# A fifth buffer for the w_ada stream, and first products on TensorE for six chunks in place of eight

## The chip, the cores and the metric

The kernel runs as one program on the eight cores of one Trainium2 chip. Each core computes one block of 128 rows of the output and, for itself, all it needs of the rows before. The metric is device time in microseconds (us) of the slowest core.

## The reference, cut to what matters

```python
cond = jax.nn.silu(c)
mod = cond @ w_ada[l] + b_ada[l]                    # c: 1 x 2048, w_ada: 2048 x 6144, float32
shift, scale, gate = jnp.split(mod, 3, axis=-1)
h = (_layernorm_noaffine(x) * (1.0 + scale[:, None]) + shift[:, None])   # x: 1024 x 2048
proj = h @ w_in[l]                                  # w_in: 2048 x 7168
...                                                 # retention and HGRN2 heads, gates
y = mixed @ w_out[l]
z = ALPHA * x + gate[:, None] * y
x = _layernorm_noaffine(z) * ln_w[l] + ln_b[l]
```

This case is about the first four lines: shift and scale are 4096 of the columns of cond @ w_ada, 32 MB of weights that every core reads for itself and multiplies by one vector.

## The kernel before

**Layout.** x comes in eight tiles x_in[t] of 128 rows by 2048, in the memory where h_hi lies later. DVE takes moments and normalises each tile, TensorE turns it (turn_x, L710) through the PSUM tensor main, ScalarE copies it to lnx_t. Then h is made of lnx_t, 16 tiles of 128 features by 1024 rows: for each k ScalarE applies scale and shift (L1146) and writes the high part h_hi (L1148), DVE the low part h_lo (L1615, low_h). The projections are sums of three products of high and low parts.

**Chunks of w_ada.** The 2048 rows are 16 blocks of 128; the columns for shift and scale go in eight column steps j. A chunk i holds 4 blocks of rows and 512 columns of step j = i // 4, 1 MB, as two DMAs of 512 KB, into ada_in[i % ABUFS]. There are 32 chunks. ABUFS is 4. DVE multiplies a block by a column of cond and adds it to one of two accumulators ada_sum[j % 2] (ada_add, L1553): the first two of a step by TENSOR_SCALAR (L1563), the rest by SCALAR_TENSOR_TENSOR (L1567). For the first PE_CHUNKS = 8 chunks DVE does 3 of 4 blocks, and TensorE the fourth by four small matmuls into aux (mod_product). mod_sums(j) on TensorE sums the accumulators over the partitions into the same columns of aux; mod_columns(j) on DVE adds the bias and frees h tiles 2j and 2j + 1 for ScalarE (mod_ready).

**SP's queue.** All large loads are issued by SP, in order: x, then for each j the chunks 4j to 4j + 3, then two ring loads of w_in (256 KB each, steps "all" and "early"). A chunk waits until the chunk ABUFS before it is used, by DVE and, for the first PE_CHUNKS, by TensorE:

```python
if i >= ABUFS:
    sp.wait_ge(ada_used, dve_products(i - ABUFS))
    if i - ABUFS < PE_CHUNKS:
        sp.wait_ge(ada_pe_used, i - ABUFS + 1)
```

**TensorE's order** in this stage: eight turn_x, mod_product 0 to 3, mod_sums(0), mod_product 4 and 5, all_step(0, 0), mod_product 6 and 7, mod_sums(1), early_step(0); then for each kp all_step(0, kp), mod_sums(kp + 1), early_step(kp). mod_product(4) waits for mod_columns(0). all_step(0, kp) needs h tiles 2kp and 2kp + 1 and is 24 matmuls of 512 columns; early_step(kp) is 42 of 256.

**DVE's order:** moments and norms of x, chunks 0 to 3 (make_bounds after chunk 0), then for each j: ada_add(4j), mod_columns(j - 1), ada_add(4j + 1), a low part of the ring, h_lo, ada_add(4j + 2), h_lo, ada_add(4j + 3). POOL makes the low part of each early load (L2153). After the last step DVE reads the early banks (read_early, L1659), and the kernel goes on with the units of projection, then retention states, then w_out.

Of the kernel before, what the change touches and what calls it, by code (L numbers as in the profile page):

```python
# [25 lines left out]
P = 128  # L26
T, D = 1024, 2048
NT, NK = T // P, D // P
# [12 lines left out]
STEPS = 8  # L41
RING = 8
OUT_RING = 25
ABUFS = 4
SMALLS_AFTER = 5
XSLOTS = 3
E_SLOTS = 12
# [86 lines left out]
AT_STEP = [(u, n) for u, (kind, _, _, _) in enumerate(UNIT) for n in range(NK if kind == "g" else STEPS)]  # L134
START_SPLITS = 2 * STEPS + 6

PE_CHUNKS = 8


def on_dve(i):  # L140

    return 3 if i < PE_CHUNKS else 4


def dve_products(i):

    return 4 * (i + 1) - min(i + 1, PE_CHUNKS)

# [138 lines left out]
def hymba_layer(nc, x, c, positions, core_tab, w_ada, b_ada, w_in, lb_logits, hg_norm_w, w_out, ln_w, ln_b, out):  # L287
# [6 lines left out]
    def place(name, at, shape, dt=F32):  # L294
        size = (int(np.prod(shape[1:])) * (1 if dt == U8 else 4) + 31) // 32 * 32
        assert start + at + size <= nc.sbuf_usable_end, (name, start + at + size - nc.sbuf_usable_end)
        return nc.alloc_sbuf_tensor_at(name, list(shape), dt, offset=start + at), at + size

    KB = 1024
# [77 lines left out]
    A0 = at  # L377
# [21 lines left out]
    def k_dec_of(n):  # L399
# [43 lines left out]
    hg_at, at = place("hg_at", at, [P, 2, P])  # L443

    ada_in = [place(f"ada_in{i}", A0 + i * 8 * KB, [P, 4, 512])[0] for i in range(ABUFS)]
    ada_sum = [[place(f"ada_sum{i}{j}", A0 + ABUFS * 8 * KB + (2 * i + j) * 2 * KB, [P, 512])[0] for j in range(2)]
               for i in range(2)]
    smalls = place("smalls", A0 + (ABUFS + 1) * 8 * KB, [P, P])[0]
    k_of = (v_buf, k_late)

    main = nc.alloc_psum_tensor("main", [P, 4, 512], F32)
# [7 lines left out]
    def sem(name):  # L459
        return ctx.enter_context(nc.semaphore(name))  # L460
# [3 lines left out]
    x_loaded = [sem(f"x_loaded{i}") for i in range(NT)]  # L464
    ada_loaded = [sem(f"ada_loaded{i}") for i in range(ABUFS)]
    set_up, x_stats, x_normed, x_turned, x_placed = (
        sem("set_up"), sem("x_stats"), sem("x_normed"), sem("x_turned"), sem("x_placed"))
# [117 lines left out]
    def _(sp):  # L585
        def ada(i):
# [5 lines that stand above are left out]
# [112 lines left out]
    def _(pe):  # L704
        def mm(*a, **k):
            return nc.tensor.matmul(*a, skip_group_check=True, **k)  # L706
# [13 lines left out]
        def mod_product(i):  # L720

            j, part = i // 4, i % 4
            if i == 0:
                pe.wait_ge(smalls_placed, 1)
                pe.wait_ge(cond_ready, 1)
            elif part == 0:
                pe.wait_ge(mod_ready, j)
            pe.wait_ge(ada_loaded[i % ABUFS], 32 * (i // ABUFS + 1))
            k = 4 * part + 3
            for c in range(4):  # L730
                last = mm(aux[:, W + 4 * j + c:W + 4 * j + c + 1], ada_in[i % ABUFS][:, 3, c * P:(c + 1) * P],
                          cond[:, k:k + 1], start=(i == 0 and c == 0), stop=False)
            last.then_inc(ada_pe_used, 1)

        def mod_sums(j):

            pe.wait_ge(ada_used, dve_products(4 * j + 3))
            if j:
                pe.wait_ge(mod_ready, j)
            for c in range(4):  # L740
                for part in range(2):
                    last = mm(aux[:, W + 4 * j + c:W + 4 * j + c + 1], ada_sum[j % 2][part][:, c * P:(c + 1) * P],
                              ones[:, 0:1], start=False, stop=(part == 1))
            last.then_inc(mod_done, 1)
# [274 lines left out]
                side(job, i)  # L1019

        all_step(0, 0)
        mod_product(6)
        mod_product(7)
        mod_sums(1)
        early_step(0)
        for kp in range(1, STEPS - 1):
# [494 lines left out]
    def _(dve):  # L1521
# [31 lines left out]
        def ada_add(i):  # L1553
            dve.wait_ge(ada_loaded[i % ABUFS], 32 * (i // ABUFS + 1))
            if i % 4 == 0 and i >= 8:
                dve.wait_ge(mod_done, i // 4 - 1)
            first = dve_products(4 * (i // 4) - 1) if i >= 4 else 0
            for kk in range(on_dve(i)):
                w, c_k = ada_in[i % ABUFS][:, kk, :], cond[:, 4 * (i % 4) + kk:4 * (i % 4) + kk + 1]
                no = (dve_products(i - 1) if i else 0) + kk  # L1560
                acc = ada_sum[(i // 4) % 2][(no - first) % 2][:]
                if no - first < 2:
                    ts(acc, w, c_k, None, ALU.mult).then_inc(ada_used, 1)  # L1563
                else:

                    dve.wait_ge(ada_used, no - 1)
                    stt(out=acc, in0=w, scalar=c_k, in1=acc, op0=ALU.mult, op1=ALU.add).then_inc(ada_used, 1)  # L1567
# [32 lines left out]
        def split_lo(steps):  # L1600
            for step in steps:
                if step[0] != "gate" and LO_NO[step][0] == "dve":
                    w_lo(step)

        def mod_columns(j):
            dve.wait_ge(mod_done, j + 1)
            sums = aux[:, W + 4 * j:W + 4 * j + 4]
            js = slice(2 * j, 2 * j + 2)
            tt(shift_t[:, js], sums[:, 0:2], ada_bias[:, js], ALU.add)
            stt(out=scale1_t[:, js], in0=sums[:, 2:4], scalar=1.0, in1=ada_bias[:, 16 + 2 * j:18 + 2 * j],  # L1610
                op0=ALU.add, op1=ALU.add).then_inc(mod_ready, 1)

        def low_h(k):
            dve.wait_ge(h_made, k + 1)
            tt(h_lo[:, k, :], lnx_t[:, k, :], h_hi[:, k, :].bitcast(F32), ALU.subtract).then_inc(h_ready, 1)  # L1615

        for j in range(1, NK // 2):
            ada_add(4 * j)
            mod_columns(j - 1)
            for part in (1, 2):  # L1620
                ada_add(4 * j + part)
                split_lo(RING_STEPS[2 * j - 3 + part:2 * j - 2 + part])
                low_h(2 * j - 3 + part)
            ada_add(4 * j + 3)
# [327 lines left out]
        for n_at, (u, n) in enumerate(AT_STEP):  # L1952
# [8 lines left out]
            if u and n == 0:  # L1961
                if UNIT[u - 1][0] == "hi":

                    i = UNIT[u - 1][1]
# [64 lines left out]
    def _(pool):  # L2029
# [128 lines left out]
        for u, (kind, i, _, _) in enumerate(UNIT):  # L2158
            if u in LO_POOL_UNITS:
                for kp in range(OWN_LO_ON_POOL - 1, STEPS, OWN_LO_ON_POOL):  # L2160
                    pool_lo(("own", u, kp))
            if kind in ("hq", "hi"):
                decay_keys(i)
                level_products(i)
            elif (kind, i) == ("rk", 0):
                make_angles()
                load_decays()
            elif (kind, i) == ("rk", 1):
                rotate_keys(0)
                rotate_queries(0)  # L2170
                weight_keys()
                centre(0)
                centre(1)
            elif (kind, i) == ("rg", 2):
                rotate_keys(1)
                rotate_queries(1)
            elif kind == "g":
                for k in range(NK):
                    if k and k + 2 < NK:
                        centre(k + 2)  # L2180
                    if k == 2:
                        pool.wait_ge(own_done, OWN_NO[OWN_NAME["own", LAST_OWN]])
                        pool.dma_start(x_own[:], x_t[:, NPRE, :]).then_inc(late_in, 16)
                    for step in SPLITS_AT[u, k]:
                        if LO_NO[step][0] == "pool":
                            pool_lo(step)
# [33 lines left out]
```

## Time and profile before

| | |
|---|---|
| median of 3 runs | 901.86 us (894.8 to 903.57) |
| profiled execution, its own time | 892.6 us |
| its span, core 1, the slowest | 890.8 us |
| spans of the eight cores | 883.0 to 890.8 us |
| TensorE busy in the span | 821.0 us (92%) |
| DVE busy in the span | 557.3 us (63%) |
| moved by DMA | 149.27 MB, mean 168 GB/s |

The rows further down are of core 1 unless they say otherwise. Rows of busy time by stretch have: the stretch and its length; busy us of TensorE (PE), its weight loads (PEld), DVE, ScalarE (ACT) and POOL, with instructions in brackets; the clock granted to TensorE as a share of full speed; the busy share of the 16 DMA engines; and GB/s. Rows in order of time have start, duration, engine, line, operation, output and inputs, shapes, how many of a kind are merged, and in square brackets the idle time before and what ended it. SPq is SP's issue of a DMA. Rows of waits have: who waits for whom, total us, times, longest. TensorE's and ScalarE's own lines are often those of a helper: L706 is every matmul, so the tiles tell them apart (aux<-vecs,ada_in is mod_product).

### The profile page before, as it was taken

The page shows a single profiled execution, that of the slowest core. Times are in us where ns is not written, and L with a number is a line of the kernel's source. Part 1 is how long each engine was busy: PE and PEld are TensorE (multiplying, and loading weights), DVE is VectorE, ACT ScalarE, POOL GpSimd, SP SyncE. Part 2 cuts the span into 40 slices and gives each one's busy share as a digit, 9 for nine tenths or more (in the row PEclk, how much of TensorE's full clock was granted, in tenths as well). Part 3 has the DMA queues.
Part 4 walks back from the last instruction along what each step waited for, and adds up shares of the span by engine and source line. Part 5 has one row for each costly group of instructions (what it writes and reads, how often), then busy time and mean ns, then how long its engine had stood idle before and what let it go on. Part 6 is the DMA issues. An engine that isn't in the chain of part 4 may idle for free. (4 is left out here: it accounts for less than half of the span.)

```text
span 890.8 us, 13632 instructions; the slowest of 8 cores (883.0 to 890.8 us)
## 1 busy us (share of the span) xinstructions
PE 821.0 (92%) x5361; PEld 748.2 (84%) x5361; DVE 557.3 (63%) x900; ACT 392.4 (44%) x656; POOL 173.7 (19%) x191
## 2 busy tenths in 40 slices
PE   2579888898999999999999999999999999999993
PEld 2468776797889998899988999999999888888782
DVE  5977788655853664425543256444737767874788
ACT  2633243368325631246322363224436655653672
POOL 0000101100600240001400015062501532320241
PEclk9958989899999999999999999999999999999998
DMA  8988999636544442533323433335338365552894
GB/s 283 309 230 258 283 280 296 209 94 181 150 132 120 151 132 73 158 115 118 121 82 122 128 108 118 120 123 156 121 97 255 121 190 164 169 157 72 234 307 166
DMA packets 129135, 149.27 MB, mean 168 GB/s; under 512 B 7960, under 2 KB 106608, under 8 KB 127664
## 3 DMA queue, kind: packets, MB, share of 16 engines
q1 hardware_dynamic: 128128, 146.99, 54.4%
q0 software_dynamic: 224, 1.31, 0.5%
q8 instruction: 42, 0.69, 0.3%
q10 hardware_dynamic: 720, 0.10, 0.1%
q14 instruction: 21, 0.17, 0.1%
HBM read 147.33 MB, written 1.05 MB: 167 GB/s over the span
## 5 line engine op out<-in xcount | busy, mean ns | idle before, releaser
L1598 DVE TENSOR_TENSOR w_low<-w_raw,w_high 128x512 fp32r<-128x512 f32 x229 | 169.9, 772 | 156.9 <-ACT w_high L1138 156.0
L1138 ACT ACTIVATE w_high<-w_raw 128x512 fp32r<-128x512 f32 x242 | 148.6, 628 | 261.3 <-DMA w_raw<-w_in 258.2
L706 PE MATMUL main<-w_high,h_hi 128*128 128x256 f32 x640 | 182.8, 286 | 1.5 <-DVE w_low L1598 1.5
L706 PE MATMUL main<-w_high,h_lo 128*128 128x256 f32 x640 | 181.1, 283 | 0.0
L706 PE MATMUL main<-w_low,h_hi 128*128 128x256 f32 x640 | 181.1, 283 | 0.0
L706 PEld LDWEIGHTS main<-w_high,h_hi 128*128 128x128 f32 x640 | 122.8, 192 | 1.9 <-DVE w_low L1598 1.9
L706 PEld LDWEIGHTS main<-w_low,h_hi 128*128 128x128 f32 x640 | 122.8, 192 | 0.0
L706 PEld LDWEIGHTS main<-w_high,h_lo 128*128 128x128 f32 x640 | 122.7, 192 | 0.0
L706 PE MATMUL main<-h_hi,w_high 128*128 128x512 f32 x256 | 104.9, 410 | 15.5 <-DVE h_lo L1615 15.5
L706 PE MATMUL main<-h_lo,w_high 128*128 128x512 f32 x256 | 102.4, 400 | 0.0
L706 PE MATMUL main<-h_hi,w_low 128*128 128x512 f32 x256 | 102.1, 399 | 0.0
L1567 DVE SCALAR_TENSOR_TENSOR ada_sum<-ada_in,vecs,ada_sum 128x512 f32<-128x512 f32 x104 | 74.5, 775 | 13.0 <-DMA ada_in<-w_ada 13.0
L706 PEld LDWEIGHTS main<-h_hi,w_high 128*128 128x128 f32 x256 | 49.7, 194 | 27.6 <-issue 12.9
L706 PE MATMUL own<-w_high,h_hi 128*128 128x256 f32 x240 | 69.6, 290 | 3.0 <-DVE w_low L1598 2.7
L706 PE MATMUL own<-w_high,h_lo 128*128 128x256 f32 x240 | 68.7, 286 | 0.0
L706 PE MATMUL own<-w_low,h_hi 128*128 128x256 f32 x240 | 68.5, 286 | 0.0
L2133 POOL COPY k_own<-g_k 128x128 f32<-128x128 f32 x8 | 4.4, 546 | 294.7 <-DVE g_s L1806 294.7
L706 PEld LDWEIGHTS main<-h_hi,w_low 128*128 128x128 f32 x256 | 49.6, 194 | 11.2
L706 PEld LDWEIGHTS main<-h_lo,w_high 128*128 128x128 f32 x256 | 49.8, 195 | 9.3
L2153 POOL TENSOR_TENSOR w_low<-w_raw,w_high 128x512 fp32r<-128x512 f32 x13 | 20.6, 1587 | 176.4 <-ACT w_high L1138 176.4
L1647 DVE SCALAR_TENSOR_TENSOR gate_acc<-w_raw,vecs,gate_acc 128x512 f32<-128x512 f32 x60 | 52.7, 878 | 1.5 <-DVE gate_acc L1644 0.5
L706 PEld LDWEIGHTS own<-w_high,h_hi 128*128 128x128 f32 x240 | 46.4, 193 | 5.4 <-DVE w_low L1598 3.8
(333 smaller groups left out, 1645.8 us busy)
## 6 DMA issues: line engine op xcount, KB each, us to landing
w_raw<-w_in SPq DMA_DIRECT2D x224, 256.0 KB, 3.5
ada_in<-w_ada SPq DMA_DIRECT2D x64, 512.0 KB, 9.0
w_raw<-w_ada SPq DMA_DIRECT2D x64, 256.0 KB, 3.1
ew_raw<-w_out SPq DMA_DIRECT2D x33, 256.0 KB, 8.7
x_in<-x SPq DMA_DIRECT2D x8, 1024.0 KB, 17.6
x_raw<-x SPq DMA_DIRECT2D x16, 448.0 KB, 3.9
w_raw<-w_out SPq DMA_DIRECT2D x18, 256.0 KB, 8.0
kx_raw<-w_out SPq DMA_DIRECT2D x6, 256.0 KB, 9.4
```

The costliest lines, as they stand in the source:

```text
L706: return nc.tensor.matmul(*a, skip_group_check=True, **k)
L1138: fn(high_of(step), raw_of(step), ACT.Copy).then_inc(w_hi_ready, 1)
L1567: stt(out=acc, in0=w, scalar=c_k, in1=acc, op0=ALU.mult, op1=ALU.add).then_inc(ada_used, 1)
L1598: tt(low_of(step), raw_of(step), high_of(step).bitcast(F32), ALU.subtract).then_inc(w_lo_ready["dve"], 1)
L1647: stt(out=gate_acc[:], in0=w_raw[:, slot, :], scalar=cond[:, k:k + 1], in1=gate_acc[:], op0=ALU.mult, op1=ALU.add).then_inc(gate_used, 1)
L2133: nc.gpsimd.tensor_copy(k_own[:, cc * P:(cc + 1) * P], g_k[:, cc, OWN])
L2153: tt(low_of(step), raw_of(step), high_of(step).bitcast(F32), ALU.subtract).then_inc(w_lo_ready["pool"], 1)
```

## The change

ABUFS goes from 4 to 5: the fifth chunk buffer lies where the accumulators were. The first pair of accumulators follows it; the second pair (odd steps) lies in the last 4 KB per partition of x_in[7], dead once x tile 7 is turned and taken by h_hi's tile 15 only in the last step. So DVE waits once, ahead of step 1, until all of x is turned. smalls moves behind the first pair. PE_CHUNKS goes from 8 to 6: TensorE takes no block of chunks 6 and 7, DVE takes all four, and the calls of mod_product(6) and (7) behind all_step(0, 0) go.

```diff
-ABUFS = 4
+ABUFS = 5
...
-PE_CHUNKS = 8
+PE_CHUNKS = 6
...
     ada_in = [place(f"ada_in{i}", A0 + i * 8 * KB, [P, 4, 512])[0] for i in range(ABUFS)]
-    ada_sum = [[place(f"ada_sum{i}{j}", A0 + ABUFS * 8 * KB + (2 * i + j) * 2 * KB, [P, 512])[0] for j in range(2)]
-               for i in range(2)]
-    smalls = place("smalls", A0 + (ABUFS + 1) * 8 * KB, [P, P])[0]
+    ada_sum = [[place(f"ada_sum{i}{j}", (A0 + ABUFS * 8 * KB, (NT * 8 - 4) * KB)[i] + j * 2 * KB, [P, 512])[0]
+                for j in range(2)] for i in range(2)]
+    smalls = place("smalls", A0 + ABUFS * 8 * KB + 4 * KB, [P, P])[0]
...
         all_step(0, 0)
-        mod_product(6)
-        mod_product(7)
         mod_sums(1)
         early_step(0)
...
+        dve.wait_ge(x_turned, 4 * NT)
         for j in range(1, NK // 2):
             ada_add(4 * j)
             mod_columns(j - 1)
```

## Rows read from the trace of the kernel before

**Rows 1.** Spans of the cores.
```profile
core 1: 890.8 us, clock 0.970
...
core 4: 883.8 us, clock 0.974
```

**Rows 2.** Busy time by stretch: the opening, the rest, and a part of the opening.
```profile
0.00:192.00 192.00, 142.96 (x847) 128.09 (x848) 143.27 (x232) 76.55 (x116) 14.23 (x16) 0.88 0.84 252
192.00:891.00 699.00, 678.02 (x4517) 620.10 (x4515) 414.07 (x669) 315.81 (x540) 159.43 (x175) 0.99 0.47 144
...
20.00:40.00 20.00, 10.78 (x83) 9.26 (x81) 19.17 (x31) 13.44 (x34) 0.00 (x0) 1.00 1.01 324
```

**Rows 3.** In order of time: first read of the early banks, core 1, core 4.
```profile
189.02 0.69 DVE L1659 COPY v_buf<-own 128x512 f32<-128x512 f32 x1 [2.18 <-PE own L706]
...
181.92 0.69 DVE L1659 COPY v_buf<-own 128x512 f32<-128x512 f32 x1 [2.65 <-PE own L706]
```

**Rows 4.** Waits of DVE (76 to 192 us) and of TensorE (42 to 192).
```profile
DVE ada_sum L1567 <- DMA ada_in<-w_ada: 11.3, 10, 2.5
...
PE main L706 <- DVE h_lo L1615: 15.5, 10, 4.1
```

**Rows 5.** DVE in order of time: chunks 1 to 3, 9, 13, 20, 24, 29.
```profile
48.57 7.05 DVE L1567 SCALAR_TENSOR_TENSOR ada_sum<-ada_in,vecs,ada_sum 128x512 f32<-128x512 f32 x9
...
76.25 2.74 DVE L1567 SCALAR_TENSOR_TENSOR ada_sum<-ada_in,vecs,ada_sum 128x512 f32<-128x512 f32 x4 [0.20 <-DMA ada_in<-w_ada]
...
95.47 2.74 DVE L1567 SCALAR_TENSOR_TENSOR ada_sum<-ada_in,vecs,ada_sum 128x512 f32<-128x512 f32 x4 [1.84 <-DMA ada_in<-w_ada]
...
126.01 0.88 DVE L1563 TENSOR_SCALAR ada_sum<-ada_in,vecs 128x512 f32<-128x512 f32 x2 [1.57 <-DMA ada_in<-w_ada]
...
140.98 0.88 DVE L1563 TENSOR_SCALAR ada_sum<-ada_in,vecs 128x512 f32<-128x512 f32 x2 [1.06 <-DMA ada_in<-w_ada]
...
162.70 2.74 DVE L1567 SCALAR_TENSOR_TENSOR ada_sum<-ada_in,vecs,ada_sum 128x512 f32<-128x512 f32 x4 [2.49 <-DMA ada_in<-w_ada]
```

**Rows 6.** Busy time by stretch of the w_ada stream: core 1, and last core 4.
```profile
44.00:50.00 6.00, 6.00 (x45) 6.00 (x44) 3.36 (x12) 4.03 (x9) 0.00 (x0) 0.78 0.36 109
50.00:68.00 18.00, 12.00 (x46) 10.90 (x47) 14.33 (x21) 4.49 (x4) 1.74 (x1) 0.50 0.96 270
68.00:78.00 10.00, 10.00 (x62) 9.19 (x61) 6.26 (x12) 3.11 (x4) 1.29 (x1) 0.84 0.76 228
78.00:165.00 87.00, 73.36 (x440) 64.62 (x439) 68.25 (x107) 31.47 (x33) 8.95 (x5) 0.93 0.97 286
...
78.00:165.00 87.00, 74.04 (x449) 64.40 (x448) 76.28 (x116) 31.57 (x34) 11.05 (x6) 0.96 0.97 295
```

**Rows 7.** TensorE's first products and SP in order of time; SP's wait, 62 to 78.
```profile
46.42 4.42 PE L706 MATMUL aux<-vecs,ada_in 128*128 128x1 f32 x32
...
47.47 11.07 SPq L595 DMA_DIRECT2D ada_in<-w_ada  x8
...
59.57 3.58 PE L706 MATMUL aux<-vecs,ada_in 128*128 128x1 f32 x16 [0.32 <-DVE vecs L1610]
...
72.16 1.84 PE L706 MATMUL aux<-vecs,ada_in 128*128 128x1 f32 x16
...
SPq L591 <- PE aux L706: 4.6, 1, 4.6
```

**Rows 8.** Waits of SP's queue from 78 to 170 us.
```profile
SPq L595 <- DVE ada_sum L1567: 15.0, 13, 2.4
```

**Rows 9.** Adds at 102 to 107 us, ns min/median/max; and POOL in order of time.
```profile
L1567 DVE SCALAR_TENSOR_TENSOR ada_sum<-ada_in,vecs,ada_sum x5: 739/742/1782, 102.4 to 107.2; 128x512 f32<-128x512 f32 x5
...
105.43 1.32 POOL L2153 TENSOR_TENSOR w_low<-w_raw,w_high 128x512 fp32r<-128x512 f32 x1 [14.60 <-ACT w_high L1138]
```

**Rows 10.** Busy time by stretch: the end of the opening.
```profile
166.00:172.00 6.00, 4.68 (x11) 3.75 (x12) 6.00 (x9) 1.26 (x2) 0.82 (x1) 0.50 0.81 252
172.00:189.00 17.00, 17.00 (x111) 15.47 (x111) 9.71 (x16) 11.20 (x18) 0.77 (x1) 1.00 0.12 37
```

## The prediction, made before the changed kernel was run

> **What bounds the kernel now.** I read the spans of the cores first, then busy time in two stretches, then the opening stretch on SP, DVE and TensorE in order of time.
>
> The profiled execution took 892.6 us, of which core 1, the slowest, spans 890.8; the cores lie between 883.0 and 890.8 [rows 1]. The median of the three runs shown is 901.86, which is 9.3 us above the profiled one. I make the sum against 892.6 and carry the difference in us over to 901.86.
>
> Cut the span at 192 us [rows 2]. Behind the cut TensorE is busy 678 of 699 us at a clock of 0.99, and DMA 0.47. Ahead of it TensorE is busy 143 of 192 and DMA 0.84. The two parts have different limits. The seam can be seen on every core as the first read of the early banks (L1659): 189.02 on core 1, 181.92 on core 4 [rows 3]. From it to the end there are 890.8 - 189.0 = 701.8 us on core 1 and 883.8 - 181.9 = 701.9 on core 4. So whatever the opening gains, the end gains; and the cores differ almost only by their opening.
>
> What limits the opening? DVE meets chunk after chunk of w_ada that has not landed: ten waits on the DMA, 11.3 us together, for the adds at L1567 alone between 76 and 192 us. TensorE waits 15.5 us, 4.1 the longest, for h_lo, which DVE makes behind those chunks [rows 4]. So it is the DMA stream: per column step j four chunks of 1 MB and two ring loads of 0.25, 4.72 million bytes. I follow chunk numbers by DVE's starts: where it waited for DMA, its start is the landing. Chunk 9 is at 76.25, 13 at 95.47, 29 at 162.70 [rows 5]. Periods of four chunks are 19.2 us from 9 to 13, and then 67.2 / 4 = 16.8.
>
> The stream has two holes on core 1 [rows 6]. From 44 to 50 us DMA is busy 0.36 and moves 109 GB/s, from 68 to 78 us 0.76 and 228; from 78 to 165 it is 0.97 and 286. The first hole: all four buffers hold chunks not yet used; chunk 4 is issued only at 47.47, when the first product on TensorE, begun at 46.42 behind the last turns of x, has used chunk 0 [rows 7]. The second: SP waits 4.6 us for TensorE at L591. That is chunk 10, which waits for mod_product(6), and this stands in TensorE's queue behind all_step(0, 0), at 72.16 [rows 7].
>
> **The change part by part.**
>
> Fifth buffer, first hole. Chunk 4 now waits for nobody and follows the two ring loads; chunk 5 waits for chunk 0 and so is issued at 47.5, chunks 6 to 8 when DVE has done with 1 to 3 (50.8 to 55.6, DVE adds from 48.57 for 7.05 us [rows 5]). At 286 GB/s the hole would have moved (286 - 109) x 6 = 1.06 million bytes; one chunk is 1.05. It fills the hole: 1.05 / 0.286 = 3.7 us sooner for all that follows. Lower bound: 2.2 us, if SP's later issue leaves 1.5 us of a gap at 48 to 50.
>
> Six product chunks, second hole. Chunk 10 now waits for chunk 5, whose product stands ahead of all_step(0, 0), done by 63.2 (59.57 + 3.58 [rows 7]). Chunk 11 waits for DVE's fourth add of chunk 6, about 66. Both are issued some ten us before their turn in the stream. Missing in 68 to 78 are (286 - 228) x 10 = 0.58 million bytes: 2.0 us.
>
> 50 to 68 us moves 270 GB/s; by 286 that is 1.0 us. The pauses there are short ones while SP waits for DVE's adds, and a chunk more in the queue covers them. Bounds 0 and 1.0; I take 0.5.
>
> 78 to 165 us. SP waits 15.0 us in 13 pieces for DVE here [rows 8], yet DMA is busy 0.97. A fifth chunk in flight may take away part of the missing share. Bounds: nothing (the queue is hardly ever empty); 295 in place of 286, what core 4 moves [rows 6], 3% of 87 = 2.7 us; and, farthest, 324 as with x at 20 to 40 us [rows 2], 12% = 10.2 us. Core 4 is the nearest, since it moves the same pieces at the same time; I take 0.8.
>
> Two more adds on DVE, for k = 3 of chunks 6 and 7: 2 x 0.74 = 1.5 us [rows 9]. DVE is busy 6.26 of the 10 us from 68 to 78, and 68.25 of the 87 behind them [rows 6], so 13.2 of a period of 16.8. Cost 0; with the cover gone 1.5, once. mod_sums(1) comes after all_step(0, 0), ending at 72; the last add of chunk 7 would end by about 70 to 71, so that stays ahead too.
>
> An add can also be held up: one of the five at 102 to 107 us took 1.78 us in place of 0.74, while POOL ran its low part at 105.43 for 1.32 us [rows 9]. POOL makes one such low part in each column step, and may now meet the added work of DVE. Price 1.04 us, once, hidden by the same slack. The Trainium skill (SBUF — State Buffer, section "SBUF: two separate sides") says that a DVE operation with two SBUF inputs and a GpSimd operation that reads SBUF hold the shared ports exclusively. By that rule every add moved from TensorE to DVE can meet such a hold, and the sum would be some 1 us less for a meeting without cover; the trace agrees in the one add of 1.78 us.
>
> TensorE loses products 6 and 7, 1.84 us from 72.16 [rows 7]. They stand ahead of mod_sums(1), so mod_columns(1) comes at about 74 in place of 76. Already within the 5.7 us above: chunk 9 is used from 74.1 and no later than its new place in the stream asks.
>
> The new wait (x_turned) stands on DVE ahead of chunk 4's adds; behind it are those adds and mod_columns(0). TensorE had done its turns when the first product began at 46.42 [rows 7], and DVE gets there at 55.6 [rows 5]: 0. The moved accumulators lie where x tile 7 was; no instruction is added. On SP no DMA is added or moved past another.
>
> From chunk 29 to the seam are 189.0 - 162.7 = 26.3 us of DVE and then TensorE work, which moves as a whole. In it the clock is 0.50 from 166 to 172 [rows 10], after TensorE's longest wait of 4.1 us [rows 4]; six us at half speed cost 3. I leave this as it is.
>
> Sum: 3.7 + 2.0 + 0.5 + 0.8 = **7.0 us**. The profiled time becomes 885.6, the median 901.86 - 7.0 = **894.9**. The costed bounds reach from 2.2 + 0 (second hole replaced by another wait) less 1.5 = 0.7 us to 3.7 + 2.0 + 1.0 + 2.7 = 9.4; with the 10.2 of the farthest row 16.9.
>
> **Rivals.**
>
> Faster stream (R1): the deeper queue also raises the rate from 78 us on. For it: SP waited 15 us there, and the best period of core 1 (chunks 20 to 24, 126.01 to 140.98) took 15.0 us against 16.8. Against: share 0.97 already. At 15.9 us, midway, four periods give 3.6 us: gain 3.7 + 2.0 + 1.0 + 3.6 = 10.3, time 891.6.
>
> Little gain (R2): the holes only move. The stream is slow because eight cores pull at once, or DVE's uses come late and SP waits for DVE where it waited for TensorE. For it: 50 to 68 us runs at share 0.96 and still moves just 270. Gain 0 to 3.7, say 2.5: 899.4.
>
> Slower (R3): TensorE's clock. It was at half for 6 us behind chunk 29; with the whole stretch from 167.3 to 189 at half, work of about 19 us at full clock would take 38, 16.5 more than now, less 7 gained: 911. It decides from about 14 us more of half clock in this stretch. Against: TensorE doesn't wait there from 172 on and the clock was 1.00 at once [rows 10].
>
> That the change does nothing at all is excluded for the first hole: chunk 4's wait is gone by construction.
>
> **How the numbers follow.** Forecast (gain 4 to 9) 0.52, R1 0.27, R2 0.17, R3 0.04. A difference of 1%, 9 us, is about what can be told from none. Faster by more than that is R1 and a small edge of the forecast: 0.28. Slower is R3 with scatter: 0.05. Within 1%: 0.67. Since the three runs already lie 8.8 us apart (894.8 to 903.57), the median itself may shift a few us. Range: 887.5 (gain 14, R1 with some of the farthest row) to 901.0 (gain 1, within R2).
>
> **What would show it.** Right: DMA share from 44 to 50 us near 0.9 on core 1 and chunk 5 used at once at 59.4; no SP wait on TensorE above 1 us between 62 and 78, share from 68 to 78 above 0.9; chunk 13 landed at about 88 to 89, seam at about 182 on the slowest core, 700 to 702 us from seam to end. Wrong: the first hole filled but another between 50 and 62 (SP waiting for DVE); a period above 17 us with share near 1 (R2); a clock of 0.5 over most of the last 20 us before the seam (R3); a period below 16 us (R1).

## The result, and the profile after

The changed kernel takes 890.3 us in the median against 897.5 for the kernel before in the same rounds; the ratio over twelve rounds is 0.995 with a 95% interval of 0.9928 to 0.9972. So it is faster by 0.5%, 4.5 us, inside the 1% that I called "within". (The two medians differ by 7.2 us, but they take in executions that the ratio leaves out.) The forecast was 7.0 us. In a second set of rounds on another occasion the ratio was 0.9973 (0.9924 to 1.0021). By itself that is 2.4 us, and the interval holds zero.

A time depends on the clock that the cores were granted: executions in which a die ran far lower, up to 9% longer, are left out of the ratios, but milder differences stay in, and in the second set all cores were at 0.96 or more in nine of the 18 executions of the kernel before that count and in one of the changed kernel's nine.

All executions on record with every core at 0.96 or more, over all occasions, give medians of 893.5 us for the kernel before (18 of them) and 889.6 for the changed one (11), a difference of 3.9. Most of the 11 are from the first set of rounds and most of the 18 from later ones, so this is rougher than a ratio within rounds, but it compares like clocks.

The profiled execution of the changed kernel does not show the gain at first sight. Its spans, answering to [rows 1]:

```profile
core 0: 888.8 us, clock 0.970
core 1: 884.9 us, clock 0.972
core 2: 885.1 us, clock 0.973
core 3: 889.0 us, clock 0.970
core 4: 887.8 us, clock 0.973
core 5: 891.7 us, clock 0.971
```

The longest is core 5, with 891.7 us, 0.9 more than the longest before. But its first read of the early banks is early. The seam in order of time, first core 0, then core 5, answers to [rows 3]:

```profile
187.23 0.69 DVE L1658 COPY v_buf<-own 128x512 f32<-128x512 f32 x1 [2.62 <-PE own L706]
...
184.23 0.69 DVE L1658 COPY v_buf<-own 128x512 f32<-128x512 f32 x1 [2.61 <-PE own L706]
```

Core 5 reached the seam 4.8 us sooner than core 1 did before, and then took 707.5 us to the end where the eight cores before had taken 698.4 to 701.9. The opening got shorter and something behind it longer; I take the two apart.

The opening first. Core 1, busy time by stretch, answers to [rows 6]:

```profile
44.00:50.00 6.00, 5.28 (x47) 5.20 (x47) 4.21 (x12) 2.78 (x7) 0.00 (x0) 1.00 0.92 256
50.00:68.00 18.00, 11.91 (x46) 10.72 (x47) 15.79 (x25) 6.67 (x8) 1.68 (x1) 0.53 0.98 292
68.00:78.00 10.00, 10.00 (x73) 9.40 (x71) 7.83 (x15) 4.78 (x5) 2.58 (x1) 0.99 0.95 284
78.00:165.00 87.00, 71.84 (x421) 62.74 (x420) 71.12 (x110) 28.87 (x31) 9.31 (x5) 0.91 0.97 285
```

Both holes are gone: 0.36 became 0.92 and 0.76 became 0.95. Behind them the stream of this core runs as before, 285 GB/s against 286. SP's waits on core 1 from 62 to 78 us, and then from 78 to 170, answer to [rows 7, 8]:

```profile
SPq L595 <- DVE ada_sum L1565: 5.2, 4, 3.1
...
SPq L595 <- DVE ada_sum L1565: 15.2, 13, 2.0
```

In the first stretch no wait for TensorE is left, but 5.2 us for DVE have come in, where 1.5 had been. In the second the wait for DVE is what it was, 15.2 against 15.0, in as many pieces: a fifth buffer didn't change it. DVE's starts on core 1, chunks 9, 13 and 29, answer to [rows 5]:

```profile
74.61 2.74 DVE L1565 SCALAR_TENSOR_TENSOR ada_sum<-ada_in,vecs,ada_sum 128x512 f32<-128x512 f32 x4 [1.22 <-DMA ada_in<-w_ada]
...
90.45 2.74 DVE L1565 SCALAR_TENSOR_TENSOR ada_sum<-ada_in,vecs,ada_sum 128x512 f32<-128x512 f32 x4 [1.13 <-DMA ada_in<-w_ada]
...
158.00 2.74 DVE L1565 SCALAR_TENSOR_TENSOR ada_sum<-ada_in,vecs,ada_sum 128x512 f32<-128x512 f32 x4 [1.46 <-DMA ada_in<-w_ada]
```

Sooner by 1.6, 5.0 and 4.7 us. Core 1 had been the worst core, so it flatters the change. For every run from here on I therefore use means over the eight cores: of a chunk's landing (the last completion that the trace has of its two DMAs), of the seam (the first read of the early banks), and of the DMA share in the two stretches with the holes. They scatter less than times do, since the time is the maximum of eight cores.

| run | share 44-50 | share 68-78 | chunk 9 | chunk 13 | chunk 29 | seam, mean | seam, last core | ratio of times (95%) |
|---|---|---|---|---|---|---|---|---|
| before | 0.46 | 0.84 | 76.7 | 94.2 | 159.6 | 185.9 | 189.0 | 1 |
| before, 2nd profile | 0.52 | 0.85 | 76.3 | 93.7 | 159.1 | 186.5 | 189.6 | |
| before, 3rd profile | 0.49 | 0.82 | 76.2 | 94.5 | 159.4 | 186.3 | 189.6 | |
| changed | 0.93 | 0.98 | 74.0 | 90.6 | 157.0 | 184.5 | 187.2 | 0.995 (0.9928 to 0.9972) |
| changed, 2nd profile | 0.91 | 0.98 | 73.3 | 90.2 | 155.7 | 183.7 | 187.3 | 0.9973 (0.9924 to 1.0021) |
| changed, 3rd profile | 0.90 | 0.96 | 73.5 | 90.4 | 156.1 | 183.4 | 188.3 | |
| five buffers alone | 0.93 | 0.92 | 72.7 | 89.7 | 155.4 | 183.3 | 187.4 | 1.0007 (0.9953 to 1.006) |
| six product chunks alone | 0.47 | 0.91 | 76.9 | 94.5 | 159.9 | 186.4 | 189.1 | 1.0013 (0.996 to 1.0066) |
| five buffers, four chunks | 0.87 | 0.96 | 74.1 | 91.1 | 156.7 | 182.5 | 184.7 | 0.999 (0.9933 to 1.0047) |
| ring loads ahead | 0.94 | 0.62 | 76.7 | 95.0 | 159.0 | 185.7 | 190.2 | 0.9998 (0.9924 to 1.0072) |
| ring loads ahead, six chunks | 0.94 | 0.97 | 76.3 | 91.3 | 156.0 | 184.4 | 186.5 | 0.9952 (0.9904 to 1.0001) |
| six buffers | 0.95 | 0.98 | 72.9 | 89.5 | 155.2 | 183.6 | 185.3 | 1.0019 (0.9964 to 1.0075) |
| half the adds | 0.90 | 0.95 | 74.2 | 90.7 | 156.4 | 183.6 | 187.2 | |
| half the bytes | 0.90 | 0.81 | | | | 171.7 | 175.9 | |

Three profiles of each kernel give chunk 29 at 159.4 before and 156.3 after, and the seam at 186.2 and 183.9. The change is worth 3.1 us at chunk 29 and 2.3 at the seam.

The seam needs one more look, since not all cores in this table ran at the same clock. Six of the 24 cores in the changed kernel's three profiles were granted 0.94 of full speed over their span (cores 0 to 3 in the second, 6 and 7 in the third), the other 18 and all 24 of the kernel before 0.97. From chunk 29 to the seam those six took 29.4 us, the 18 took 27.0, and the 24 before 26.8. Among cores at 0.97 the change is therefore worth 3.2 us at chunk 29 (159.4 to 156.2) and 3.0 at the seam (186.2 to 183.2). In the table, some or all cores were at 0.94 also with five buffers alone, ring loads ahead with six chunks, six buffers, half the adds and half the bytes; the landings are the safer columns there.

Where do the 3 us come from? The bytes moved, as means of eight cores and of three profiles of each kernel, say it by stretch. The last column is the difference times the length, divided by 286 GB/s, and so an estimate; the four add up to 3.6 us where chunk 29 came 3.1 sooner:

| stretch, us | GB/s before | GB/s changed | term of the forecast | worth, us |
|---|---|---|---|---|
| 44 to 50, first hole | 155 | 269 | 3.7 | 2.4 |
| 50 to 68 | 272 | 285 | 0.5 | 0.8 |
| 68 to 78, second hole | 252 | 288 | 2.0 | 1.3 |
| 78 to 155, behind the holes | 291 | 287 | 0.8 (up to 165) | -0.9 |

### The profile page after: what moved, and what is told of

It is laid out like the page before. It is cut to its first block and busy times, and to the rows that moved or that the text cites. A ratio compares the mean times of both kernels' runs of the same rounds, so it can differ in the third digit from the quotient of the medians.

```text
span 891.7 us, 13601 instructions; the slowest of 8 cores (879.9 to 891.7 us)
## 1 busy us (share of the span) xinstructions
PE 821.0 (92%) x5345; PEld 746.1 (84%) x5345; DVE 558.7 (63%) x902; ACT 393.5 (44%) x656; POOL 174.8 (20%) x191
## 3 DMA queue, kind: packets, MB, share of 16 engines
HBM read 147.33 MB, written 1.05 MB: 166 GB/s over the span
## 5 line engine op out<-in xcount | busy, mean ns | idle before, releaser
L1596 DVE TENSOR_TENSOR w_low<-w_raw,w_high 128x512 fp32r<-128x512 f32 x229 | 167.2, 756 | 164.3 <-ACT w_high L1136 163.7
L1565 DVE SCALAR_TENSOR_TENSOR ada_sum<-ada_in,vecs,ada_sum 128x512 f32<-128x512 f32 x106 | 76.8, 783 | 10.2 <-DMA ada_in<-w_ada 10.2
```

The source lines that it names most:

```text
L1596: tt(low_of(step), raw_of(step), high_of(step).bitcast(F32), ALU.subtract).then_inc(w_lo_ready["dve"], 1)
```

## The experiments

**The changed kernel once more.** No edit; it ran beside the three that follow.

> The changed kernel once more, timed on the same chip as the three beside it. The sum of the prediction asks for 7.0 us less than before, the rounds shown so far for 4.5 (ratio 0.995). Theory A (the holes in the w_ada stream are filled, 3.7 + 2.0 us, and what comes behind gives a little back): 3 to 7 us less. Rival R2 (the holes only move): 0 to 3.7 less. Rival R1 (a faster stream): 9 or more less.

Measured: 0.9973, 2.4 us less, with an interval that holds both zero and 7. By time alone, theory A and rival R2 can't be told apart on this occasion; R1 (9 us or more) is out. I go by the landings below.

**Five buffers alone.**

```diff
 ABUFS = 5
-PE_CHUNKS = 6
+PE_CHUNKS = 8
...
         all_step(0, 0)
+        mod_product(6)
+        mod_product(7)
         mod_sums(1)
```

> Only the fifth buffer (ABUFS 5), with TensorE's products for chunks 6 and 7 kept behind all_step(0, 0). Theory A: the hole at 44 to 50 us is filled (DMA share about 0.9 in place of 0.36), the hole at 68 to 78 us stays, now for chunk 11, which waits for the product of chunk 6; but it starts from a stream that is a chunk ahead, so SP's wait on TensorE is longer rather than shorter. Time about 3.7 us below before. If the holes only move, the share at 68 to 78 falls below 0.76 and the time is within 2 us of before.

Chunk 29 landed at 155.4, 4.0 us sooner than before, and thus no later than with the whole change. The second hole shrank by itself, from a share of 0.84 to 0.92 on the mean of the cores. SP's waits on core 1 from 62 to 80 us:

```profile
SPq L591 <- PE aux L706: 3.4, 1, 3.4
```

SP still waits 3.4 us for TensorE, where it waited 4.6 before and a longer wait was expected, but a chunk more is in the queue by then, so part of the wait is covered. The 4.0 us are those of the buffer as a whole, and not of the first hole alone: by bytes moved, as in the table above, 2.6 come from the first hole, 1.0 from 50 to 68 us, 0.5 from the second hole and nothing from behind it. The ratio of times, 1.0007, doesn't show the 4 us, though its interval reaches down to 0.9953; two executions with all cores at 0.96 or more took 889.8 and 893.6 us, against 893.8 in the median of nine of the kernel before on the same occasion. More can't be said of the time.

**Six product chunks alone.**

```diff
 ABUFS = 4
-PE_CHUNKS = 8
+PE_CHUNKS = 6
...
         all_step(0, 0)
-        mod_product(6)
-        mod_product(7)
         mod_sums(1)
```

> Only six product chunks (PE_CHUNKS 6, four buffers). Theory A: the hole at 44 to 50 us stays (share about 0.4), SP's wait on TensorE at 62 to 78 us is gone and the share at 68 to 78 is above 0.9 on every core; time about 2.0 us below before. If DVE's two more adds or their meetings with POOL have a price in this place, the time is at or above before.

Chunk 29 at 159.9 against 159.4, seam 186.4 against 186.2, time 1.0013: nothing. SP's waits on core 1 from 62 to 80 us:

```profile
SPq L595 <- DVE ada_sum L1565: 3.9, 3, 2.1
```

The kernel before, core 1 from 62 to 78 us, has this beside its wait of 4.6 us for TensorE:

```profile
SPq L595 <- DVE ada_sum L1567: 1.5, 2, 0.9
```

On this core SP doesn't wait for TensorE there any more, but 3.9 us for DVE, which now has four blocks of chunks 6 and 7 to add and reaches them behind h_lo. With four buffers a chunk's load waits for the chunk four before it, and whichever engine is the last to use that one holds the queue. But that is not the whole answer: on cores 0, 3 and 4 SP's waits from 60 to 80 us, for both engines together, fell from 7.5, 6.3 and 4.8 us to 3.0, 3.5 and 3.4. The share rose from 0.84 to 0.91 and not above 0.9 on every core (core 1 had 0.86); by bytes that is 0.5 us. From 78 to 122 us the cores then moved 286 GB/s each in place of 291, which takes back 0.8. Of the 2.0 us in the sum nothing arrived at chunk 29. Why the rate behind the hole was lower stays open.

**Five buffers, four product chunks.**

```diff
-PE_CHUNKS = 6
+PE_CHUNKS = 4
...
         mod_sums(0)
-        for part in range(2):
-            mod_product(4 + part)
```

> Five buffers, and TensorE's products for chunks 0 to 3 only; DVE takes all blocks from chunk 4 on, two more adds (1.5 us) than the changed kernel, at 56 to 62 us. Theory A: chunks 9 and 10 no longer wait for TensorE, which they did not need anyway, and DVE has slack: same as the changed kernel within 1 us. If DVE's adds in this stretch are on the path, 1 to 2 us slower than the changed kernel.

Chunk 29 at 156.7, inside the scatter of the changed kernel's three profiles (155.7 to 157.0). Time 0.999, the changed kernel's 0.9973 within its interval. Two more adds at this place cost nothing that can be measured beside the changed kernel.

**Ring loads into the first hole, four buffers.** Does the buffer help, or any bytes in the hole?

```diff
-            for step in RING_STEPS[2 * j:2 * j + 2]:
+            for step in RING_STEPS[0:8] if j == 0 else RING_STEPS[2 * j:2 * j + 2] if j >= 4 else ():
                 ring_load(step)
```

> The kernel before (four buffers, eight product chunks) with another filling for the first hole: SP issues the eight ring loads of the first four column steps at once behind chunk 3, 1.5 MB more than before at this place, and none in steps 1 to 3. Theory A (any bytes that fill the hole at 44 to 50 us bring all chunks behind forward): DMA share 0.9 in this hole, chunk 29 lands 3 to 4 us sooner than before on the mean of the cores, as with the fifth buffer. Rival B (it is the buffer that helps, by more slack between SP and DVE all along): chunk 29 as before, about 159.6 us.

The first hole was filled (0.94), and chunk 29 stayed at 159.0. Read at face value that is rival B. But look at where the bytes were lost again. Core 1, 68 to 78 us, and SP's wait for TensorE from 62 to 80:

```profile
68.00:78.00 10.00, 10.00 (x56) 8.81 (x55) 7.05 (x13) 0.00 (x0) 0.00 (x0) 0.84 0.57 172
...
SPq L591 <- PE aux L706: 7.4, 3, 6.3
```

The second hole grew: its share fell from 0.84 to 0.62 on the mean of the cores. By bytes, filling the first hole gave 2.6 us and the wider second one took back 2.2. Four ring loads (1 MB) more than before now stand ahead of chunk 9, which lands at 76.7 all the same, so the stream is a chunk ahead by then. But chunk 10 waits for all_step(0, 0) as before, and SP has no load in its queue that could go ahead of it.

**The same with six product chunks.** It separates the two readings.

> Four buffers; the eight ring loads issued in the first hole as in the run before it, and six product chunks, so that no chunk waits for a product behind all_step(0, 0). With eight chunks the filled first hole came back as a wider second one (share 0.62 from 68 to 78 us, SP waiting 7.4 to 7.8 us for TensorE). Theory A2 (what counts is that both holes are gone; whichever one is left takes the gain back): share above 0.9 in both, chunk 29 on the mean of the cores at 155.5 to 157 us, as with the fifth buffer. If with only four buffers DVE's late use still holds SP, it stays at 158 or later.

Core 1:

```profile
44.00:50.00 6.00, 4.68 (x43) 4.44 (x41) 4.10 (x14) 3.70 (x9) 0.00 (x0) 1.00 0.96 286
68.00:78.00 10.00, 10.00 (x45) 8.34 (x45) 9.49 (x16) 0.20 (x1) 0.58 (x1) 0.75 0.97 287
```

Both shares are high (0.94 and 0.97 on the mean of the cores), and chunk 29 is at 156.0, with four buffers. Theory A2 holds, rival B falls: what brings chunk 29 forward is a stream without holes. It needs both holes closed; a fifth buffer does this nearly alone, as its slack also covers the wait at the second place. The ratio, 0.9952 (0.9904 to 1.0001), is like the changed kernel's, without its memory. So the six product chunks are worth 3.0 us at chunk 29 beside the ring loads (159.0 to 156.0) and nothing that can be measured beside four or five buffers in the old order.

**Six buffers.** A sixth chunk buffer in the rows of x tile 6, for chunks 5 to 23.

```diff
+BUF = [i % 6 if i < 24 else (i - 24) % 5 for i in range(32)]
...
+    ada_in.append(place("ada_in5", 6 * 8 * KB, [P, 4, 512])[0])
...
-            if i >= ABUFS:
-                sp.wait_ge(ada_used, dve_products(i - ABUFS))
+            old = last_in(i)
+            if old is not None:
+                sp.wait_ge(ada_used, dve_products(old))
...
+            elif BUF[i] == 5:
+                sp.wait_ge(x_turned, 4 * 7)
```

> The changed kernel with a sixth chunk buffer for chunks 5 to 23, in the rows of x tile 6, dead once they are turned. Theory A (the stream has no holes left and runs at its ceiling of 286 to 291 GB/s per core): chunk 29 at 155.5 to 157 us on the mean of the cores as with five, time within 1 us of the changed kernel. Rival R1 (depth raises the rate): chunk 29 at least 2 us sooner, rate from 78 to 155 us above 293.

Chunk 29 at 155.2, 1.1 us sooner than the mean of the changed kernel and 0.2 sooner than five buffers alone; 290 and 285 GB/s in 78 to 122 and 122 to 155 us; time 1.0019. It is just below the 155.5 that theory A allowed, but R1 asked for 2 us and 293 GB/s. Depth doesn't raise the rate: R1 falls. Nothing shows that this version beats the changed kernel.

**Half the adds.** From chunk 8 on DVE leaves out two of four blocks, so shift and scale lack these products.

```diff
-    return 3 if i < PE_CHUNKS else 4
+    return 3 if i < PE_CHUNKS else 4 if i < 8 else 2
```

> The changed kernel with two of four blocks left out of DVE's adds from chunk 8 on, so shift and scale lack these products; all is still loaded. DVE has 8 adds of 0.67 us less in each column step and gives buffers back up to 1.5 us sooner. Theory A (the stream is the limit): chunk 29 lands as in the changed kernel, 155.5 to 157 us on the mean. Rival (SP's waits for DVE hold the stream): 2 us sooner or more.

Chunk 29 at 156.4, seam 183.6, as in the changed kernel. A column step has 5.4 us less of DVE work, and chunks 9, 13 and 29 land no sooner. On core 1 SP's waits for the adds from 78 to 170 us fell from 17.6 to 13.1 us, and the stream gained nothing by it.

**Half the bytes.** Of the chunks from 8 on only the first 512 KB are loaded.

```diff
-            for h in range(2):
+            for h in range(2 if i < 8 else 1):
```

> The changed kernel with only the first half (512 KB) of every chunk from 8 on loaded; DVE's work is whole, on the rest of what the buffer held, so half of the shift and scale columns are wrong. The stream then carries 2.5 in place of 4.5 MB per column step. Theory A (the stream is the limit, DVE is next with 13.2 us of work in a step): column steps of 13.2 to 14 us in place of 16.4, chunk 29 at about 142 us, seam about 14 us sooner, and the kernel as much faster. Since DVE then sets the pace alike on all cores, more pairs of neighbouring cores should reach the seam within about 1 us of each other; if two neighbours in step disturb each other's loads, these have a DMA share of 0.47 or more from 190 to 400 us, and one of them takes 3 to 6 us longer from seam to end. If it is no matter of being in step, the shares stay at 0.43 to 0.46.

The seam is at 171.7, 12.2 us sooner than the changed kernel's 183.9, where about 14 was expected. DVE now is the bound. Core 1:

```profile
78.00:122.00 44.00, 42.59 (x248) 38.24 (x248) 44.00 (x66) 16.60 (x18) 12.24 (x4) 0.88 0.63 185
```

DVE is busy 44.00 of 44 us, DMA 0.63. The two runs together show that the stream bounds the opening, and that DVE is next, 12 us on. The other part of the expectation missed: the closest pair of neighbours was 1.79 us apart at the seam, so nothing was in step, and all shares from 190 to 400 us were 0.41 to 0.43. Of the rule on neighbours, further down, this run shows only the case without the condition.

**Both kernels profiled again.**

> The kernel before, profiled again, for the spread of one kernel's profiles: mean landing of chunk 29 within 1.5 us of 159.6, mean seam within 1.5 us of 185.9. If two neighbouring cores reach the seam within 1.1 us of each other, both show a DMA share of 0.47 or more from 190 to 400 us and one takes 3 us or more longer from seam to end than the cores of its own clock; otherwise all shares are 0.43 to 0.46.

> As before2: mean landing of chunk 29 within 1.5 us of 159.6 and seam within 1.5 us of 185.9; the same rule for neighbours in step.

> The changed kernel, profiled a third time: mean landing of chunk 29 at 155.5 to 157.5 us, mean seam at 183 to 185. Pairs of neighbours within 1.1 us of each other at the seam: DMA share of 0.47 or more and one core late by 3 us or more; else 0.43 to 0.46.

All six numbers of the openings fell where they should. The rule on neighbours held for the two pairs that met its condition: 4 and 5 of the kernel before, second profile, 1.05 us apart, with shares of 0.47 and 0.49 and 4.2 us between their times from seam to end; and 6 and 7 of the changed kernel, third profile, 0.01 us apart, with 0.49, 0.52 and 3.3 us. It missed in one place, as core 2 of the kernel before, second profile, had 0.47 without being in step.

## Why the prediction was right, and where it missed

Direction, size class and range were right: 894.9 was forecast from 901.86, 0.8% less; measured is 0.5% less, and 890.3 lies in the range. That the time itself came out 4.6 us below the forecast, nearer to R1's 891.6, says nothing for R1: the median of three that I started from lay 4.3 us above the median of twelve. That 890.3 fell within the range is in part luck of this kind. By its steps:

- **What bounds.** Right. Half the adds changed nothing and half the bytes moved the seam by 12.2 us. That the end gains whatever the opening gains holds on the mean, not core by core. Cores at 0.97 of the clock that were not in step with their neighbour took 700.7 us from seam to end before (22 cores, 698.3 to 706.4) and 700.3 after (12 cores, 697.6 to 702.1). The six in step at this clock in the changed kernel took 704.1, and four out of step at 0.94 took 706.5. The 700 to 702 us came from two cores of one profile.
- **First hole, 3.7 us.** Right in kind: the hole closed, and five buffers alone brought chunk 29 forward by 4.0 us. But the term was too large for the chip as a whole, as I had read it from core 1 of one profile, which moved 109 GB/s in the hole. The same core moved 206 and 173 in the other two profiles, and the mean of all was 155. On that mean the filled hole is worth 2.4 us.
- **50 to 68 us, 0.5.** Right: 0.8 on the mean of the cores, within its bounds of 0 and 1.0.
- **Second hole, 2.0 us.** This step failed. I took the missing bytes of core 1, and took for granted that with the wait for TensorE gone the queue would run on. On the mean of the cores only 1.2 us were missing there, at 252 of 286 GB/s. Six product chunks alone gave 0 us at chunk 29: on core 1 SP waited 3.9 us for DVE where it had waited 1.5, and what the hole gave on the mean (0.5) was lost behind it. With five buffers the hole had partly closed by itself (0.92). I had priced the two holes as a sum, but they are in series in one queue, as the ring loads show, where filling the first widened the second by nearly as much. A buffer's slack pays for both. The part of R2 that says "SP waits for DVE where it waited for TensorE" was true on core 1.
- **78 to 165 us, 0.8.** This step failed too, and with the wrong sign. The mean rate of the eight cores from 78 to 155 us was 290 to 292 GB/s in the three profiles of the kernel before, 286 to 289 in those of the changed one, and 291 with five buffers alone. The loss, 0.9 us, is about what the second hole gave beyond five buffers alone (1.3 against 0.5). All eight profiles with six or four product chunks and whole loads lie at 286 to 289, so the products moved to DVE may have a price here. No run shows by what way, and the ring loads ahead with eight product chunks are at 288 too, though there the wide hole reaches past 78 us. The cause stays open. That core 4 moved 295 before was no reserve that a buffer opens: in the changed kernel it moved 284 from 78 to 122 us and 285 from 122 to 165. Six buffers didn't raise the rate either.
- **DVE's two adds, the meeting with POOL, the new wait: 0.** Right to within 1 us: chunk 29 landed at 156.3 with the two adds, at 156.7 with four, and at 155.4 with none, the last two in one profile each. The meetings with POOL are real. Every add that took more than 0.9 us (1.75 to 1.79 in place of 0.74) began while POOL ran an instruction, 28 on the eight cores before and 29 in the changed kernel, three of these at 66 to 69 us. The two adds hardly made them more.
- **From chunk 29 to the seam, unchanged.** Right at like clock: 27.0 us against 26.8. The plain mean, 27.6, holds the six cores at 0.94, with 29.4.
- **The rivals.** R1 is out by the six buffers. R3 did not come: from 166 us to the seam no core at 0.97 lost more than 3.4 us to the lower clock, in the changed kernel as in the one before, where R3 asked for 7 us more.

At the seam the sum was 7.0, measured 3.0 on the mean of the cores at 0.97, 2.3 on that of all, and 1.8 on the last one (189.4 to 187.6 as means of three). The timed rounds say 4.5 with an interval of 2.5 to 6.5, and 2.4 with one of -2 to 7. These agree at 2 to 5 us. More can't be said from these runs. Of the signs that the prediction named, both shares rose above 0.9 as means, but chunk 13 landed at 90.4 and not at 88 to 89, and the last seam was at 187.2 to 188.3 and not at about 182.

## What to carry to other kernels

Holes in a transfer stream are not added up by their missing bytes. Ask for each hole who waits next in the same queue once the first wait is gone, and try each cure alone. Here the buffer alone was worth the whole change at chunk 29, and the other cure alone nothing; yet two cures that were each worth next to nothing alone, and used no extra memory (loads that need no chunk buffer put into the first hole, and the late product taken off TensorE), were together as good as the buffer. Read the size of a hole from all cores and more than one profile. Where the metric is the slowest of eight cores, judge a change of 0.5% by means over the cores of a landing or a seam, which repeated to 0.5 us here for the kernel before and to 1.3 for the changed one (chunk 29, three profiles of each), compare cores at the same granted clock, and use the times only to see that they don't contradict it.

## What the hardware showed that I had not expected

Neighbouring cores whose seams lie close together, here called in step, have slower loads behind the seam. Take the pairs 0/1, 2/3, 4/5 and 6/7 and the distance of their seams, each counted from its own core's start. Cores 4, 5 and 6 of the changed kernel, in this order, where 4 and 5 reached the seam 0.52 us apart and 6 was 5.6 us from 7:

```profile
190.00:400.00 210.00, 203.82 (x1345) 185.69 (x1344) 113.45 (x206) 90.62 (x141) 31.20 (x42) 1.00 0.48 135
...
190.00:400.00 210.00, 202.97 (x1335) 184.49 (x1334) 113.79 (x206) 89.20 (x140) 31.17 (x42) 1.00 0.50 135
...
190.00:400.00 210.00, 206.86 (x1376) 189.25 (x1374) 113.39 (x207) 92.17 (x142) 30.93 (x42) 1.00 0.46 139
```

Cores 4 and 5 move 3% less than core 6 at a higher busy share, so their packets take longer, and TensorE is busy 3 to 4 us less. Its waits on core 5 from 190 to 400 us, first in the changed kernel, then in the one before (where 4 and 5 were 6.4 us apart):

```profile
PE own L706 <- DVE w_low L1596: 4.4, 4, 1.6
PE main L706 <- DVE w_low L1596: 1.8, 3, 1.2
...
PE own L706 <- DVE w_low L1598: 1.9, 2, 1.6
PE main L706 <- DVE w_low L1598: 0.7, 2, 0.4
```

Over the 14 profiles there are 56 pairs. Of the 15 that were at most 1.15 us apart, 14 have a core with a share of 0.49 to 0.53; the fifteenth (1.07 us) has 0.46 and 0.44. Of the 41 farther apart none has more than 0.47. Within a pair in step the times from seam to end differ by 4.1 us on the mean, in the others by 2.0. The 1.15 us are drawn after the fact; 1.1 us stood on record before the last three profiles. All cores read the same weights in the same order, so two in step may ask for the same rows at the same moment. That this is the reason was not tested: no run set cores apart on purpose, and I have no start times of two cores on one clock. The Trainium skill (HBM Reference, section "Specifications (TRN2)") says that two cores share the bandwidth of a memory domain, about 358 GB/s for each. A shared bandwidth alone doesn't explain what is seen: these two move 135 GB/s each in this stretch, and pairs out of step move as much without delay.

For this change it means that a part of what the opening gains can be lost behind it, on a core whose neighbour happens to be in step. In the first profile of the changed kernel core 5 reached the seam at 184.23 and ended last, 707.5 us later. Pairs in step were 1 of 12 in three profiles of the kernel before and 4 of 12 in three of the changed one; whether the change makes them likelier can't be told from so few.
